# The first sum of squares accumulated by TensorE instead of GpSimd in a transformer block on eight cores

### What does this kernel compute?

```python
def rmsnorm(x, g):
    xf = x.astype(jnp.float32)
    y = xf * lax.rsqrt(jnp.mean(xf * xf, axis=-1, keepdims=True) + EPS)
    return (y * g.astype(jnp.float32)).astype(x.dtype)

def swiglu(h, w_gate, w_up, w_down):
    return (jax.nn.silu(h @ w_gate) * (h @ w_up)) @ w_down

x = x + 0.5 * swiglu(rmsnorm(x, ffn1_norm[l]), ffn1_w_gate[l], ffn1_w_up[l], ffn1_w_down[l])
```

### Which lines change?

TensorE multiplies each tile of squares by a matrix of ones in float32 and accumulates over the eight tiles in the PSUM slot of `stat1`, behind the products of the same tile. POOL sets the ones at the start, ScalarE no longer copies them, and the split of `acc` falls away for this norm. The second norm is as before. `square_done` and `squares_added` keep their meaning for ScalarE's two buffers, with `squares_added` now raised by TensorE.

```diff
-            def wide_pair(n, u, ready, between=None):
+            def wide_pair(n, u, ready, between=None, after=None):
...
                         if k == KT - 1:
                             mm.then_inc(sem["group_done"], 1)
+                    if after:
+                        after(k)
...
-            wide_pair(N["f1_up0"], U["f1_up0"], 0)
-            stat_parts(N["stat1"], 1)
+            def token_squares(k):
+
+                pe.wait_ge(sem["square_done"], k + 1)
+                for half, c0 in enumerate(HALVES):
+                    mm = pe.matmul(bank(N["stat1"], half), ones_r[:].bitcast(F32), (T1, T2)[k % 2][:, c0:c0 + 512], start=k == 0, stop=k == KT - 1,
+                                   skip_group_check=True)
+                mm.then_inc(sem["squares_added"] if k < KT - 1 else sem["sums_done"], 1)
+
+            pe.wait_ge(sem["ones_set"], 1)
+            wide_pair(N["f1_up0"], U["f1_up0"], 0, after=token_squares)
...
-                stat_parts(N["stat2"], 2)
+                stat_parts(N["stat2"], 1)
...
                 if k >= 2:
-                    act.wait_ge(sem["squares_added"], max(1, k - 2))
+                    act.wait_ge(sem["squares_added"], k - 1)
                 act.activation((T1, T2)[k % 2][:], xt[:, k], ACT.Square).then_inc(sem["square_done"], 1)
             hi(-1)
             act.wait_ge(sem["constants_in"], 16)
-            act.activation(ones_r[:], ones, ACT.Copy)
-            act.wait_ge(sem["squares_added"], KT - 1)
-            act.activation(acc_parts[:, 0], acc[:], ACT.Copy).then_inc(sem["sums_hi"], 1)
             root(T2[:], T1[:], "stat1")
...
-            sums_low(1)
             mean(T1[:], slot(N["stat1"])).then_inc(sem["group_read"], 1)
...
-            squares(0, 0)
+            pool.memset(ones_r[:].bitcast(F32), 1.0).then_inc(sem["ones_set"], 1)
             squares(KT, KT - 1, keep_own)
```

More of the change, by code:

```diff
@@ L340, in build @@
             "second_mean", "result_squares", "result_sums", "result_ready", "result_stored", "vector_step", "pool_step",
-            "gains_in", "sums_hi", "sums_lo", "diff_queries_cleared")
+            "gains_in", "sums_hi", "sums_lo", "diff_queries_cleared", "ones_set")
         sem = {name: semaphore(name) for name in names}
@@ L1202, in _ @@
             lo(U["rk"])
-            sums_low(2)
+            sums_low(1)
             mean(T1[:], slot(N["stat2"])).then_inc(sem["group_read"], 1)
```

### Where does the old version spend its time?

The page is one execution under the profiler, slowest core; times in us unless marked ns, Lnnn a source line. Parts: engine busy times, 40 slices in busy tenths (PEclk is TensorE's granted clock), DMA queues, the critical chain, the costliest instruction groups (busy, mean ns, idle before and its releaser), DMA issues.

```text
span 1269.2 us, 16153 instructions; the slowest of 8 cores (1262.0 to 1269.2 us)
## 1 busy us (share of the span) xinstructions
PE 1235.4 (97%) x7038; PEld 1085.8 (86%) x7038; DVE 501.3 (40%) x637; ACT 288.5 (23%) x430; POOL 130.5 (10%) x98
## 2 busy tenths in 40 slices
PE   4999999999999999999999999999998999999998
PEld 3788888888888888888888889988987999999997
DVE  6753332233232233332323665336538722222063
ACT  3222111111111111111111440143225432200113
POOL 5100000000000000000000325004213051000100
PEclk9999999999999999999999999999998999999999
DMA  7121112111111111122111241155313493887872
GB/s 230 36 81 38 38 58 67 50 50 36 39 45 63 51 44 32 42 69 64 44 32 32 61 149 37 36 173 137 72 51 106 165 342 110 269 267 252 279 243 87
DMA packets 38719, 129.31 MB, mean 102 GB/s; under 512 B 4712, under 2 KB 5608, under 8 KB 38520
## 3 DMA queue, kind: packets, MB, share of 16 engines
q1 hardware_dynamic: 35568, 121.55, 30.5%
q10 hardware_dynamic: 3080, 6.72, 2.0%
HBM read 124.14 MB, written 0.52 MB: 98 GB/s over the span
## 4 chain that ended last, share of the span: by engine, by line
PE 94%; DVE 3%; DMA 1%; ACT 0%; issue 0%; SPq 0%; POOL 0%; DVEq 0%; POOLq 0%; ACTq 0%
PE ps L443 21%; PE ps L445 21%; PE ps L444 21%; PE ps L488 17%; PE ps L497 3%; PE ps L499 3%; PE ps L498 3%; DVE r L1154 1%; PE ps L693 1%; DMA xt<-in_x 1%; DVE r L1150 1%; DMA raw<-in_w_dk 1%; PE ps L642 1%; PE ps L575 1%; PE ps L740 1%; PE ps L616 0%
## 5 line engine op out<-in xcount | busy, mean ns | idle before, releaser
L443 PE MATMUL ps<-r,w_hi 128*128 128x512 f32 x800 | 313.7, 392 | 20.2 <-DVE r L1154 19.0
L444 PE MATMUL ps<-r,w_hi 128*128 128x512 f32 x800 | 312.9, 391 | 0.0
L445 PE MATMUL ps<-r,w_lo 128*128 128x512 f32 x800 | 312.7, 391 | 0.0
L443 PEld LDWEIGHTS ps<-r,w_hi 128*128 128x128 f32 x800 | 151.0, 189 | 54.3 <-DVE r L1154 21.5
L445 PEld LDWEIGHTS ps<-r,w_lo 128*128 128x128 f32 x800 | 151.1, 189 | 31.7
L444 PEld LDWEIGHTS ps<-r,w_hi 128*128 128x128 f32 x800 | 151.2, 189 | 31.3
L848 ACT ACTIVATE w_hi<-raw 128x1024 fp32r<-128x1024 f32 (+2 forms) x99 | 95.3, 964 | 201.7 <-PE ps L445 160.4
L443 PE MATMUL ps<-hd,w_hi 128*128 128x512 f32 x352 | 136.9, 389 | 0.0
L444 PE MATMUL ps<-hd,w_hi 128*128 128x512 f32 x352 | 136.9, 389 | 0.0
L445 PE MATMUL ps<-hd,w_lo 128*128 128x512 f32 x352 | 136.9, 389 | 0.0
L1114 DVE TENSOR_TENSOR w_lo<-raw,w_hi 128x1024 fp32r<-128x1024 f32 (+2 forms) x90 | 110.8, 1232 | 61.3 <-ACT w_hi L848 61.1
(11 more groups left out here) (245 smaller groups left out, 1596.9 us busy)
## 6 DMA issues: line engine op xcount, KB each, us to landing
raw<-in_w_gate SPq DMA_DIRECT2D x28, 512.0 KB, 3.7
raw<-in_w_up SPq DMA_DIRECT2D x25, 512.0 KB, 3.6
raw<-in_w_down SPq DMA_DIRECT2D x18, 384.0 KB, 3.2
raw<-in_w_down SPq DMA_DIRECT2D x16, 320.0 KB, 2.9
raw_more<-in_w_up SPq DMA_DIRECT2D x10, 512.0 KB, 4.8
raw_late<-in_w_gate SPq DMA_DIRECT2D x9, 512.0 KB, 4.6
raw_late<-in_w_up SPq DMA_DIRECT2D x9, 512.0 KB, 4.5
xt<-in_x SPq DMA_DIRECT2D x8, 512.0 KB, 12.6
```

Source lines behind the costliest of these rows:

```text
L443: pe.matmul(dst, w[0], x_hi, start=first, stop=False, skip_group_check=True)
L444: pe.matmul(dst, w[0], x_lo, start=False, stop=False, skip_group_check=True)
L445: return pe.matmul(dst, w[1], x_hi, start=False, stop=last, skip_group_check=True)
```

### How long did it take before?

| what | value |
|---|---|
| time, median of 2 runs | 1268.62 us (1267.93 to 1269.32) |
| the profiled execution's own time | 1270.93 us |
| its span, slowest core (fastest core) | 1269.2 us (1262.0 us) |
| granted TensorE clock, mean by core | 0.994 to 0.997 |
| PE busy | 1235.4 us, 97% |
| DVE, ACT, POOL busy | 501.3, 288.5, 130.5 us |
| the chain that ended last | PE 94%, DVE 3%, DMA 1% |
| eight loads of x: last issue; issue to landing, min, median, max | 6.9 us; 7.9, 12.6, 15.4 us |
| records of PE from 12.88 to 17.15 us; from 18.19 to 24.48 us | 0.63 us; 0.39 to 0.40 us |
| DVE L1150 on one tile: shortest, longest | 0.740, 2.876 us |

### What was expected?

TensorE was taken to bound the kernel almost everywhere, and after the change the opening too: 12.3 + 21.8 + 2.6 + 13.8 = 50.5 us against 47.4, so 3 us later. Forecast 1271.5 us, range 1267.5 to 1275.0.

### Faster or slower?

New time over old: 1.0041, so close to no change.

| | before | after |
|---|---|---|
| time, median | 1268.62 us (2 runs) | 1274.13 us (11 runs, 1273.14 to 1275.72) |
| ratio after / before | | 1.0041, 95% interval 1.003 to 1.0052 |
| span of the profiled execution, slowest core | 1269.2 us (core 7) | 1272.3 us (core 3) |
| the same, mean over the eight cores | 1264.65 us | 1268.60 us |

The kernel became slower by 0.41%, 5.2 us of 1268.6 (3.8 to 6.6 by the interval). All ratios compare executions in which no die ran disturbed, so a few single times far above the others are left out.

The account below looks back on a forecast made before the run.

Parts of the forecast that it names:

- POOL's additions slow VectorE, and the waits go without them: Opening: without POOL, VectorE's low part takes 1.28 us instead of 3.30; TensorE's 6.7 us of waits after its start should go.
- The products cost 32 x 0.43 = 13.8 us: Opening: sixteen plain float32 products of 512 columns leave two records each, at a pitch of 0.43 us, 13.8 us in all.
- The opening ends at 50.5 us, 3 us later: Opening: TensorE becomes its bound and ends the sums at 50.5 us, against 47.4 before.
- 2.6 us for a half clock at the start: Opening: term of the 50.5 us sum, 2.6 us added for TensorE's half clock in the first five microseconds.
- What follows waits for the sums at the same distance as before: Behind the opening: work waiting for the sums keeps its distance to them, so no time is added there.
- a shift of the opening moves the end by as much: Whole kernel: TensorE, busy 97% of the span, bounds almost everywhere, so shifting its opening work moves the end equally.
- The rival: Opening: a plain pass costs only 0.23 us, sums 7.4 us, opening ends near 44 us, kernel 1265.5 us; no separate chance given.

### Why was the prediction right about the opening and too small for the whole?

**Main cause.** The change puts sixteen plain float32 products of 512 columns into the opening, at 0.86 us each, 13.8 us of TensorE, the engine that sets the end; it frees VectorE of POOL's additions in return, which is worth only 9.4 us, and drops four older products, worth 0.9. With POOL's additions cut away and no products added, the opening (read up to TensorE's first product behind the first sums) ended 9.4 us earlier than before and the time was 0.9917 of before. With the same sixteen products made of fp32r operands instead of plain float32 ones, the opening was 9.9 us shorter from TensorE's first product on, and the time fell from 1.0002 to 0.9924 of before (both with a later wait in POOL, told below). The account closes. From TensorE's first product until it is free of the sums, in the mean of the eight cores, it was 35.5 us before and 26.02 with the additions cut away. 26.02 - 0.93 for the four old products + 13.76 for the new ones - 0.75 of waits still left there, which products fill, is 38.10; the changed kernel measured 37.9.

**POOL's additions slow VectorE, and the waits go without them: right.** VectorE's low part, the second of its two instructions on a tile, went from 3.30 us to 1.28, TensorE's waits after its start from 6.7 us to none, and with only the additions cut away the kernel took 1259.3 us. A part of the gain was no wait and wasn't named in the prediction: before, TensorE's granted clock fell behind a wait of 3.04 to 3.08 us (0.66 from 27 to 32 us on core 7) on each of the eight cores, and it stayed at 1.00 through the opening on every core without the additions. The Trainium skill, "SBUF — State Buffer", section "Who interferes with whom", says that a VectorE instruction with two inputs in SBUF contends with a GpSimd one that reads SBUF, for ports that are an exclusive lock. The trace agrees: an addition of POOL took 18.28 / 6 = 3.05 us, and what stood beside it took 3.30 us instead of 1.28.

**The products cost 32 x 0.43 = 13.8 us: right.** The 0.43 was carried over from narrower products to a width at which the rows read had no plain float32 product; measured were 1.72 us for two products, 13.8 for all sixteen. The Trainium skill, "FP8 and Floating Point Precision", section "TensorE Precision Notes", says that true FP32 takes four passes through the array. By that rule a product would cost 4 x 0.23 = 0.92 us, an estimate by that page; the trace has 0.86, 3.7 times the split one.

**The opening ends at 50.5 us, 3 us later: right.** TensorE was free of the sums at 50.6 us on the slowest core, 3.2 us later, and 2.7 us later in the mean of the cores. The sum had 2.6 us for a half clock at the start; 50.61 - 12.49 - 21.84 - 13.76 leaves 2.5, so the size is right. Its cause isn't settled: the split products follow there at 0.43 us instead of 0.23, as they did before from 28.50 to 30.63 us, where the granted clock was 0.66 over the five microseconds around them; but from 12 to 17 us the profile's granted clock reads 1.00.

**"What follows waits for the sums at the same distance as before": wrong.** This is the step that failed, together with the one told next. The diff takes two ScalarE copies away, and with them the place where the square root's table was loaded ahead of the wait for the mean. Two waits now stand side by side before the root, the one for the constants and the one for the mean, and the load of 1.28 us comes after the mean. In the kernel before, the low part of the fourth weight unit was ready at 57.78 us and used at 58.3, a margin of 0.5 us; 1.28 - 0.5 is 0.78, and TensorE's new wait is 0.76 us on each of the eight cores. From when TensorE is free of the sums to VectorE's work on the memory tokens near 940 us it took 893.62 us before and 894.18 in the changed kernel, in the mean of the cores, 0.6 us more, and moving the wait for the constants ahead gave 1.1 us back. The times alone can't show this: 0.9998 against 1.0002 of before. That the load goes behind a second wait because an instruction can carry only one is argued, not shown; that the position of this wait decides it is shown. The Trainium skill, "ScalarE: Activation LUTs", section "What ACT_TABLE_LOAD costs", puts a load at about 1283 ns and a drain of about 1380 ns with it. The load agrees with the trace (1.28 us). The drain doesn't show: the mean was there at 50.81 + 1.22 = 52.03 us, the load started at 52.11 and the root at 53.40, 1.29 us behind the load's start, and here the measurement decides.

**That a shift of the opening moves the end by as much: wrong.** The prediction put everything behind the opening at nothing, and a collision far behind it has a part in the time. Near 955 us POOL splits weights while VectorE makes the first difference of the softmax. On cores whose TensorE keeps the full granted clock before, three splits stand back to back beside VectorE's two instructions, which take 2.40 and 2.90 us instead of 1.04 and 0.74; TensorE waits 4.4 us instead of 0.9, its granted clock falls, and the core ends some 5 us later. This holds for three of the eight cores before and four of eight after. With POOL's third split made to wait for VectorE's difference, no core waited 4.4 us, and the ratio went from 1.0041 to 1.0002 in the changed kernel and from 1 to 0.9978 in the one before. Between these two, 1.0024 or 3.0 us are the change's own.

**The size.** Forecast were 1271.5 us, 2.9 us more than before or a ratio of 1.0023; measured are 1274.1 us and 1.0041. The mean span of the cores grew by 3.95 us: 2.7 in the opening, 0.6 from there to the work on the memory tokens, and 0.7 behind it, where one core more of the eight fell into the collision. So the opening's part was foreseen, and 1.2 us were not. What the time shows above that, some 1.2 us, lies within its interval. The metric is the slowest core of eight, and in both profiles that was one that had collided, at 4.2 to 4.4 us of span (1272.3 and 1269.2, against 1268.1 and 1264.8 with that split held back). Whether the collision weighs more on the changed kernel stays open.

**The rival**, that each of the 32 records of the plain products costs only the 0.23 us of a split one and the kernel takes 1265.5 us, fell: a record costs 0.43.

### What carries over to other kernels?

Before moving a sum to TensorE to free another engine, price its products by their operand type: here sixteen plain float32 products ate 13.8 us for 9.4 us gained, while the same products on squares rounded to fp32r took 3.7 us in all. With a wait in POOL elsewhere in both, the kernel with the fp32r products took 0.9924 / 0.9978 = 0.9946 of the kernel before. When a diff removes instructions from ScalarE, look where the table load ahead of the next function goes, and at the margin of the chain behind it: 1.28 us against a margin of 0.5. On eight cores the slowest one decides, so look for what parts the cores into groups before explaining a difference of a few microseconds.

### What did the runs show of the hardware?

- VectorE's product on one element per row (72x1) took 2.40 us beside POOL's splits, as long as one of them (7.09 / 3 = 2.36), and 0.15 us where POOL was idle. Here a tiny instruction was held as long as a large one.
- After the same wait of 2.2 us for the memory operand, TensorE's granted clock fell on some cores and not on others, in the same execution. In the kernel before, the changed one and the one without POOL's additions, all ten cores whose clock stayed at 1.00 over the next nine microseconds then waited 4.4 us and lost their clock after that; none of the fourteen at 0.81 did. In the changed kernel the latter needed 322.6 us from there to the end, the former 327.5. That the lower clock is what lets them miss the collision fits all 24 cores and is argued, not shown.
- In the opening of the kernel before, a wait of TensorE of 3.04 to 3.08 us was followed by a lower granted clock on all eight cores, and on all eight again with the later wait in POOL; on the three cores of these sixteen that have two such waits it fell only behind the second.
- One wait added to POOL near 955 us, with no work changed, made the kernel before 0.22% faster (0.9966 to 0.9989).
